# Gate, query and output products of a hybrid decoder step: from three fp32r passes with tokens stationary to one fp32 product with raw weights stationary

## What was changed

The units gC, q, gB and gA (`ACROSS`) and the output are computed in fp32 from the raw pieces, without cuts. Weights are stationary in blocks of 128 by 128, and 132 columns move: 128 own tokens and the 4 of the sample. So results stand with features in the partitions; three heads go to a product bank and the fourth to the sample's bank. The tokens come by a new transfer into `x_own`, and VectorE multiplies them by the norm's gain and by each token's scale. The turns of q and gB go; gates are multiplied in behind the turns of the branches, and the retention decay of q moves to the scales of its norm. Stores of the new keys and values move from ScalarE's queue to GpSimd's. A ring place of an uncut piece is given back when TensorE has read it. y is stored with features in the partitions, in three groups of 3, 3 and 2 blocks of 132 columns.

```diff
+ACROSS = ("gC", "q", "gB", "gA")
+W_SLOT = (1, 0, 1, None, None, None, None, 1, 2)
+SLOT_BEFORE = {u: max(v for v in range(u) if W_SLOT[v] == W_SLOT[u]) for u in range(len(UNITS))
+               if W_SLOT[u] is not None and W_SLOT[u] in W_SLOT[:u]}
...
 FEED += [("x", 1, None, 4), ("w", 2, 0, 5), ("w", 2, 1, 5), ("w", 2, 2, 6), ("w", 2, 3, 6), ("t", 0, None, 6), ("t", 1, None, 7),
          ("x", 2, None, 8)]
-FEED += [("w", 3, p, 11 + p // 2) for p in range(4)] + [("t", 2, None, 12), ("t", 3, None, 13), ("x", 3, None, 14), ("x", 4, None, 14)]
+FEED += [("t", 2, None, 11), ("t", 3, None, 11)] + [("w", 3, p, 11) for p in range(4)] + [("x", 3, None, 14), ("x", 4, None, 14)]
 FEED += [("t", 4, None, 16)] + [("w", 4, p, 17 + p // 2) for p in range(4)]
 FEED += [("t", 5, None, 19), ("x", 5, None, 20), ("x", 6, None, 20)]
-for _u, _hs in ((5, 22), (6, 25), (7, 27), (8, 30)):
-    FEED += [("w", _u, p, _hs + p // 2) for p in range(4)]
+for _u, _hs in ((5, (22,) * 4), (6, (25,) * 4), (7, (27, 27, 28, 29)), (8, (30, 30, 31, 31))):
+    FEED += [("w", _u, p, _hs[p]) for p in range(4)]
 FEED += [("x", 7 + _j, None, 38 + 4 * _j) for _j in range(NCH - 3)]
-FEED += [("o", e, None, 58 + e // 2 if e < 8 else 54 + e) for e in range(N_OUT)]
+FEED += [("o", e, None, 60) for e in range(N_OUT)]
...
-CUT = [i for i, f in enumerate(FEED) if f[0] not in "ts"]
+UNCUT = [i for i, f in enumerate(FEED) if f[0] == "o" or (f[0] == "w" and UNITS[f[1]] in ACROSS)]
+CUT = [i for i, f in enumerate(FEED) if f[0] not in "ts" and i not in UNCUT]
...
-        mix_c_hi = sb("mix_c_hi", [P, H, P], F32R)
-        mix_c_lo = sb("mix_c_lo", [P, H, P], F32R)
-        mix_s = sb("mix_s", [P, 3, P])
-        ga = sb("ga", [P, GW])
-        ga_s = sb("ga_s", [P, P])
-        gbT = sb("gbT", [P, H, P])
-        gbT_s = sb("gbT_s", [P, P])
-        qT = sb("qT", [P, H, P])
+        mix = sb("mix", [P, 3, H, W])
+        r_own = sb("r_own", [P, W])
+        ga = sb("ga", [P, H * W])
+        gbT = sb("gbT", [P, H, W])
+        qT = sb("qT", [P, H, W])
...
+            x_own = sb("x_own", [P, KD, W], scope=r)
...
+            def across_bank(name, h):
+
+                return bank_of(name)[:, h * W:(h + 1) * W] if h < H - 1 else smp[:, 0:W]
+
+            def across(name, half):
+
+                u = U[name]
+                if half == 0:
+                    pe.wait_ge(*bank_free(name))
+                    if name == "gC":
+                        pe.wait_ge(S_["x_own_set"], 2)
+                        pe.wait_ge(S_["kvr_s_set"], 1)
+                        pe.wait_ge(S_["qr_s_set"], 1)
+                    else:
+                        pe.wait_ge(S_[{"q": "gc_last_set", "gB": "q_last_set", "gA": "gb_last_set"}[name]], 1)
+                for k in range(4 * half, 4 * half + 4):
+                    i = feed_index("w", u, k // 2)
+                    if k % 2 == 0:
+                        pe.wait_ge(*arrived(i))
+                    for h in range(H):
+                        at = (k % 2) * GW + h * DH
+                        mm = pe.matmul(across_bank(name, h), raw_piece(i)[:, at:at + DH], x_own[:, k, :],
+                                       start=(k == 0 and h in (0, H - 1)), stop=(k == KD - 1), skip_group_check=True)
+                        if k == 4 * half + 3 and h == 0:
+                            mm.then_inc(S_["hs_done"], 1)
+                    if k % 2 == 1:
+                        mm.then_inc(S_["raw_read"], 1)
...
+                if name in ACROSS:
+                    across(name, half)
+                    return
...
-                if hs == 20:
-                    pe.wait_ge(S_["q_s_set"], 1)
-                    turn_one("q_s", tok_s[:])
-                if hs == 23:
-                    pe.wait_ge(S_["q_tok_set"], 1)
-                    turn_heads("q", ga)
-                if hs == 27:
-                    pe.wait_ge(S_["gb_set"], 1)
-                    turn_heads("gB", ga)
-                if hs == 28:
-                    pe.wait_ge(S_["gb_s_set"], 1)
-                    turn_one("gB_s", tok_s[:])
...
-            def out_sample(es):
-
-                for e in es:
-                    i = feed_index("o", e)
-                    pe.wait_ge(*arrived(i))
-                    piece = raw_piece(i)
-                    if e == 4 * OUT_BRANCHES.index("B"):
-                        pe.wait_ge(S_["mix_bs_set"], 1)
-                    h = e % 4
-                    for g in range(4):
-                        mm = pe.matmul(smp[32 * g:32 * g + 32, 0:2 * P], mix_s[:, e // 4, 32 * h:32 * h + 32],
-                                       piece[:, g * 2 * P:(g + 1) * 2 * P], start=(e == 0), stop=(e == N_OUT - 1),
-                                       skip_group_check=True)
-                    mm.then_inc(S_["raw_read"], 1)
...
-            mixes = {"C": (mix_c_hi, mix_c_lo), "B": (mix_b_hi, mix_b_lo), "A": (mix_a_hi, mix_a_lo)}
-            def out_rows(e, cols):
-
-                m_hi, m_lo = (t[:, e % 4, :] for t in mixes[OUT_BRANCHES[e // 4]])
-                return three_pass(out_bank(cols), m_hi, m_lo, wo_part(e, 0)[:, cols], wo_part(e, 1)[:, cols],
-                                  e == 0, e == N_OUT - 1)
+            def out_block(i, n, e):
+
+                piece = raw_piece(feed_index("o", e))
+                at = Y_BLOCKS[i][n] * P
+                return pe.matmul(out_bank(i, n), piece[:, at:at + P], mix[:, e // 4, e % 4, :], start=(e == 0 and n == 0),
+                                 stop=(e == N_OUT - 1), skip_group_check=True)
 
             last = N_OUT - H
             for e in range(last):
-                branch = OUT_BRANCHES[e // 4]
-                if e % 4 == 0:
-                    pe.wait_ge(S_[f"mix_{branch.lower()}_hi_set"], 1)
-                    pe.wait_ge(S_[f"mix_{branch.lower()}_lo_set"], 1)
                 if e == 0:
 
                     pe.wait_ge(*result_read(("k", NCH - 1)))
                     pe.wait_ge(S_["gates_read"], 3 * len(JOBS))
-                wait_cut(feed_index("o", e))
-                for cols in Y_GROUPS:
-                    out_rows(e, cols)
-                out_sample((8, 9, 10, 11) if e == 7 else ())
+                    pe.wait_ge(S_["mix_c_set"], 1)
+                    pe.wait_ge(S_["mix_cs_set"], 1)
+                if e == 4:
+                    pe.wait_ge(S_["mix_b_set"], 1)
+                pe.wait_ge(*arrived(feed_index("o", e)))
+                for i, blocks in enumerate(Y_BLOCKS):
+                    for n in range(len(blocks)):
+                        mm = out_block(i, n, e)
+                mm.then_inc(S_["raw_read"], 1)
                 if e == 0:
                     chunk_state(NCH - 1)
                 if e == 1:
                     own_cross()
-                if e == 6:
+                if e == 5:
                     pe.wait_ge(S_["om_a_set"], 1)
                     turn_heads("oA", om_a)
 
-            pe.wait_ge(S_["mix_a_hi_set"], 1)
-            pe.wait_ge(S_["mix_a_lo_set"], 1)
-            for i, cols in enumerate(Y_GROUPS):
-                for e in range(last, N_OUT):
-                    if i == 0:
-                        wait_cut(feed_index("o", e))
-                    mm = out_rows(e, cols)
+            pe.wait_ge(S_["mix_a_set"], 1)
+            pe.wait_ge(*turn_read("oA_s"))
+            for i, blocks in enumerate(Y_BLOCKS):
+                for n in range(len(blocks)):
+                    for e in range(last, N_OUT):
+                        if i == 0 and n == 0:
+                            pe.wait_ge(*arrived(feed_index("o", e)))
+                        mm = out_block(i, n, e)
                 mm.then_inc(S_["y_done"], 1)
...
+                if i in UNCUT:
+                    return
...
+                    act.activation(r_own[:], tr[:, P:2 * P + DS], ACT.Copy).then_inc(S_["r_own_set"], 1)
...
-                    act.activation(gc_s[:], sample_part("gC"), ACT.Silu, scale=col(RC + NCH)).then_inc(S_["gc_s_set"], 1)
-                    main_done("gC")
-                    act.activation(gc[:], bank_of("gC")[:], ACT.Silu, scale=col(RC + OWN)).then_inc(S_["gc_set"], 1)
...
+                    act.activation(gc[:, 0:H - 1, :].rearrange("p h n -> p (h n)"), bank_of("gC")[:, 0:(H - 1) * W],
+                                   ACT.Silu).then_inc(S_["gc_set"], 1)
+                    act.activation(gc[:, H - 1, :], smp[:, 0:W], ACT.Silu).then_inc(S_["gc_last_set"], 1)
...
-                    ins = dve.tensor_tensor(wo_part(a, 1), src, wo_part(a, 0).bitcast(F32), ALU.subtract)
...
+                if hs == 13:
+                    dve.wait_ge(S_["x_own_in"], 16)
+                    dve.wait_ge(S_["r_own_set"], 1)
+                    for k in range(KD):
+                        ins = dve.scalar_tensor_tensor(out=x_own[:, k, 0:P], in0=x_own[:, k, 0:P], scalar=ng[:, k:k + 1],
+                                                       in1=r_own[:, 0:P], op0=ALU.mult, op1=ALU.mult)
+                        if k < KD - 1:
```

(136 more changed lines are left out.)

171 lines of the change are left out of this document (53 added, 118 removed).

## What the kernel has to compute

```python
def _layer(x, pos0, s0, h0, conv_buf, kbuf, vbuf, norm_g, w_in, w_out, ret_g, ...):
    h = _rmsnorm(x, norm_g)
    proj = jnp.einsum('btd,de->bte', h, w_in)            # d 1024, ten parts of 512 (kc, vc: 256)
    qa, ka, va, ga, xb, gb, qc, kc, vc, gc = jnp.split(proj, SPLIT_IDX, axis=-1)
    oa, s_new = _retention(qa, ka, va, s0)
    oa = _rmsnorm(oa, ret_g)
    ob, h_new, conv_new = _rglru(xb, conv_buf, h0, pos0, ...)
    oc, k_new, v_new = _swa_prompt(qc, kc, vc, sinks)     # the sample: _swa_sample, with a cache
    mixed = jnp.concatenate([oa * jax.nn.silu(ga), ob * jax.nn.silu(gb), oc * jax.nn.silu(gc)], axis=-1)
    y = x + jnp.einsum('bte,ed->btd', mixed, w_out)       # 1536 by 1024
    return y, s_new, h_new, conv_new, k_new, v_new
```

## The kernel as it stood

| what | value |
|---|---|
| time, median of 3 runs | 263.7 us |
| profiled execution, its own time | 262.93 us |
| its span, slowest core | 261.1 us |
| spans of all cores | 259.5 to 261.1 us |
| PE busy, share of the span | 253.8 us, 97% |
| PEld busy | 207.0 us, 79% |
| DVE busy | 171.4 us, 66% |
| ACT busy | 170.9 us, 65% |
| POOL busy | 35.1 us, 13% |
| HBM read | 38.47 MB |
| DMA mean | 155 GB/s |
| granted TensorE clock, mean of the cores | 0.998 to 1.000 |
| PE waits that the trace names, in total | 4.2 us |

### Its profile

One profiled execution on the slowest core, in us unless ns is written; L12 is line 12 of the kernel. 1 busy time (PEld: TensorE's weight loads), 2 busy tenths in 40 slices (PEclk: granted clock), 3 DMA queues, 4 the chain that ended last, 5 costly groups with the idle time before them and its releaser, 6 DMA issues.

```text
span 261.1 us, 5084 instructions; the slowest of 8 cores (259.5 to 261.1 us)
## 1 busy us (share of the span) xinstructions
PE 253.8 (97%) x1978; PEld 207.0 (79%) x1978; DVE 171.4 (66%) x345; ACT 170.9 (65%) x319; POOL 35.1 (13%) x75
## 2 busy tenths in 40 slices
PE   7999999989999999999999999999999989999995
PEld 6669989978998998987776877767885768678874
DVE  2698793578687899966313489362499916895622
ACT  4598974584893468658399943997846597495300
POOL 2001869040101000030000102000000000000200
PEclk9999999999999999999999999999999999999999
DMA  6999999689939519599730002011020203079012
GB/s 169 282 356 311 344 299 321 188 219 288 286 122 274 184 55 271 181 281 323 220 108 0 3 0 80 0 40 43 1 80 3 85 37 83 3 211 283 10 63 80
DMA packets 12984, 40.40 MB, mean 155 GB/s; under 512 B 1696, under 2 KB 2992, under 8 KB 12960
## 3 DMA queue, kind: packets, MB, share of 16 engines
q1 hardware_dynamic: 11328, 37.29, 46.5%
q0 software_dynamic: 624, 1.84, 2.5%
q10 hardware_dynamic: 1008, 0.93, 1.0%
HBM read 38.47 MB, written 1.84 MB: 154 GB/s over the span
## 4 chain that ended last, share of the span: by engine, by line
PE 75%; DVE 9%; ACT 7%; DMA 4%; ACTq 2%; issue 1%; SPq 1%; DVEq 0%
PE product L526 15%; PE product L527 14%; PE product L528 14%; DMA slices<-in_slices 4%; PE sample L577 3%; DVE jobs_cv L1333 3%; PE gate L526 2%; PE gate L720 2%; PE gate L528 2%; PE gate L527 2%; PE sample L878 2%; PE state L733 2%; ACT ig L1040 2%; DVE jobs_tt L1367 1%; PE sample L526 1%; PE sample L527 1%
## 5 line engine op out<-in xcount | busy, mean ns | idle before, releaser
L526 PE MATMUL product<-w,xr_hi 128*128 128x512 f32 x128 | 52.3, 409 | 0.0
L527 PE MATMUL product<-w,xr_hi 128*128 128x512 f32 x128 | 50.4, 394 | 0.0
L1260 DVE SCALAR_TENSOR_TENSOR w<-raw,ng,w 128x512 fp32r<-128x512 f32 x64 | 43.6, 743 | 10.2 <-ACT w L970 10.2
L528 PE MATMUL product<-w,xr_lo 128*128 128x512 f32 x128 | 50.2, 393 | 0.0
L970 ACT ACTIVATE w<-raw,ng 128x512 fp32r<-128x512 f32 x64 | 40.4, 714 | 3.5 <-issue 3.5
L526 PE MATMUL product<-xr_hi,w 128*128 128x256 f32 (+1 forms) x112 | 32.5, 290 | 1.1 <-DVE xb L1391 1.1
L527 PE MATMUL product<-xr_lo,w 128*128 128x256 f32 (+1 forms) x112 | 31.5, 281 | 0.0
L528 PE MATMUL product<-xr_hi,w 128*128 128x256 f32 (+1 forms) x112 | 31.4, 280 | 0.0
L526 PEld LDWEIGHTS product<-w,xr_hi 128*128 128x128 f32 x128 | 24.2, 189 | 8.9 <-issue 4.2
L528 PEld LDWEIGHTS product<-w,xr_lo 128*128 128x128 f32 x128 | 24.1, 188 | 5.6
L527 PEld LDWEIGHTS product<-w,xr_hi 128*128 128x128 f32 x128 | 24.1, 188 | 4.5
(11 more groups left out here) (349 smaller groups left out, 520.6 us busy)
## 6 DMA issues: line engine op xcount, KB each, us to landing
raw<-in_w_units SPq DMA_DIRECT2D x32, 512.0 KB, 6.9
raw<-in_w_out SPq DMA_DIRECT2D x12, 512.0 KB, 4.5
raw<-in_x_T SPq DMA_DIRECT2D x11, 512.0 KB, 8.6
slices<-in_slices SPq DMA_DIRECT2D x7, 384.0 KB, 9.5
raw<-in_x_rows SPq DMA_DIRECT2D x5, 512.0 KB, 8.4
next_rows<-in_x_rows SPq DMA_DIRECT2D x1, 512.0 KB, 9.5
bias<-in_c_bias POOLq DMA_DIRECT2D x1, 512.0 KB, 7.3
x_res<-in_x_rows SPq DMA_DIRECT2D x1, 512.0 KB, 5.6
```

Source lines behind the costliest of these rows:

```text
L526: pe.matmul(out, a_hi, b_hi, start=first, stop=False)
L527: pe.matmul(out, a_hi, b_lo, start=False, stop=False)
L528: return pe.matmul(out, a_lo, b_hi, start=False, stop=last)
L1260: ins = dve.scalar_tensor_tensor(out=w_part(a, 1)[:, k, :], in0=src[:, kk * GW:(kk + 1) * GW], scalar=ng[:, k:k + 1], in1=w_part(a, 0)[:, ...
```

## Expected

TensorE, busy 97% of the span, was taken as the bound. From 263.7 us: stream about 2.2 us shorter (53.6 removed, 51.4 added), perhaps 2 us of waits regained, 1 to 3 us of new waits; forecast 261.2 us, range 256.5 to 266.5.

## Measured

Run time went up by 2.7%.

The change made the kernel slower: 270.97 us (median; before, in the same comparison, 263.61 us), ratio 1.0272 with an interval of 1.0236 to 1.0307. The profiled execution took 270.06 us, its slowest core 268.2 us.

A forecast was written before the change was run, and what follows sets the result against it.

The forecast's parts named there:

- The exchange of products: TensorE's stream in the four units and the output: 53.6 us removed, 51.4 us of fp32 products added, about 2.2 us shorter.
- old waits: TensorE's waits of about 4 us for ScalarE's and VectorE's cuts of 28 weight pieces: perhaps 2 us comes back.
- The own tokens' transfer: Ahead of gC: tokens ready near 56 to 58 us, gC could start near 57; 1 to 3 us allowed, k/v weights included.
- The weights of k and v: Behind gA: they come later as raw pieces hold ring places until read; 1 to 3 us allowed, tokens' wait included.
- The strongest way to slower: In each of the four units the ring falls behind by half a landing, 3.6 us, giving 275.9 us.

## Review

### Why the prediction was wrong

The main cause: the change let TensorE wait in three new places and run at half clock behind the first, on some cores behind the others too. With those waits taken away and the products untouched, the median span of cores at full clock (mean granted clock above 0.97) fell from 267.35 to 255.2 us, below the 260.4 us of the kernel before. The fp32 products are not dearer; what was built around them cost 12.2 us and hid a gain of 5.2 us.

- *The exchange of products, forecast as 2.2 us less work on TensorE and perhaps 2 us of old waits regained.* This step held, the gain being about 1 us larger than forecast. An fp32 product with 132 columns moving took 0.225 to 0.228 us, where 0.23 was worked out from state products of the same form. Without the new waits the kernel was 5.2 us below the one before. Of the 4 us of old waits, 1.4 us is a wait at the start that every kernel here keeps. Those for VectorE on the slowest core (1.1 and 0.4 us) are absent from the change's trace; the one for ScalarE (1.3 us) was still 1.2 us there on seven cores, and 0.2 to 0.3 us at full clock once the softplus chain was moved.
- *The own tokens' transfer, seen as ready near 56 to 58 us, with gC due near 57 us.* This step failed. The arrival was about right: 57.5 us on one core, and gC began at 57.0 to 58.8 us on the eight. The other end was not: TensorE was ready for gC at 53.4 to 54.7 us and waited 3.6 to 4.8 us. gC's start was taken from the kernel before, where gC's 1.9 us stretch for the sample tokens ran ahead of it, and on the slowest core a wait of 1.1 us; the forecast took such a stretch out of its sum, but left gC's start where it was. It gave 1 to 3 us to this and the weights of k and v together.
- *What a pause costs beyond itself: left out.* Behind the pause the granted clock was 0.50, and gC took 9.5 us in the mean of eight cores (10.4 on the worst) instead of 7.3. When TensorE multiplied a constant block through the same pause, the clock stayed at 1.00 in gC and the span was 2.0 us less. Taking the tokens from what was on the core already, which ends pause and half clock together, gave back 6.25 us. Pause and clock together are the largest miss.
- *The weights of k and v, feared late because raw pieces hold their ring places.* The wait came (0.6 to 2.1 us ahead of v), but mostly from elsewhere: VectorE's softplus chain, 5.2 us, had been moved between two cuts of those weights. Moving that chain alone, with the ring as it was, ended this wait and took 2.65 us off the span. The pieces of k and v do land late: VectorE idled 7.2 us ahead of k's last cut, and on four of eight cores TensorE waited 0.3 to 0.8 us for a raw piece of v. The ring was not changed in any run, so its part was not tested by itself.
- *The third wait, 2.5 us for a bank that VectorE empties instead of ScalarE: not foreseen.* It was removed only together with the softplus move and the tokens' edit. With the tokens' edit alone the span was 261.1 us, with all three 255.2, so moving softplus and the state product is worth 5.9 us together, with the clock that follows these waits. The bank's share in that was not measured alone.
- *The strongest way to slower: the ring behind by half a landing in each of four units, 275.9 us.* It did not happen: q, gB and gA ran without a named wait on all eight cores. The time rose by 7.4 us for other reasons.

The 12.2 us add up roughly. Means over the eight cores of the change's profile are 4.1 us of wait ahead of gC, 1.4 ahead of v and 2.5 for the bank, 2.2 of half clock in gC, 1.1 of wait for ScalarE and 0.3 for v's raw piece, 11.6 us in all. Half clock behind the second and third places, seen on one core each in that profile, is part of the rest.

### What to carry to other kernels

When an exchange on the limiting engine comes out nearly even, the result is decided by what the exchange needs around it: read every moved wait, every operation that changes its engine and every operation put elsewhere in another engine's order, and set its ready time against the time at which the limiting engine will be there *after* the change, which is earlier if old waits or work ahead of it go. Price a pause of TensorE with the slower work behind it as well: here 3.6 to 4.8 us of waiting brought 1.7 to 3.1 us of half clock with it. Such prices overlap: when the first pause was filled, the clock fell behind a later wait on more cores. And before a transfer is moved up a queue, see what small transfers stand behind it: 512 KB put ahead of 8 KB that VectorE needed first left 1.9 to 4.9 us of the wait.

### What the runs showed of the hardware that was not expected

The granted clock fell behind the pause of 3.6 to 4.8 us ahead of gC on all eight cores of the change; behind the wait of 0.6 to 2.1 us ahead of v it fell on one core of eight (0.76 in 130 to 137 us, the others 1.00), and there twelve passes took 4.6 us instead of 2.8. Behind the 2.5 us wait for the bank it fell on one core of eight in the change, on three of four at full clock in the run that filled the first pause with constant products, and on three of the four that were at 1.00 there in the run with only the tokens' edit (0.61 to 0.82 in 193 to 199 us). So a wait of the same length cost its own time on some cores and some of the clock besides on others. Once TensorE worked again after the long pause on core 3, products took 0.44 us until about 63 us, 5 to 6 us of work, before the clock was full again; on core 6 they did so until about 60.5 us.
